# High and low parts for the mean squares, a swapped order of products, and VectorE's order at layer ends, in a four-layer fp32 transformer kernel

## What was changed

- In the hybrid layers ScalarE copies the squares `Xd` to a high part `sqh` (fp32r, in `xx[4]`), VectorE subtracts to get a low part `sql` (in `xx[5]`), and TensorE forms the sums of squares from two fp32r matmuls in place of one float32 matmul. `blk` is copied once to an fp32r tile. VectorE's subtraction stands ahead of the low parts that `ahead(m + 17)` makes.
- In `couple` the second group of features runs its low-part products first.
- In the neighbourhood attention VectorE computes `shares_na(6)` before `out_na(4)`, and `shares_na(7)` before the next low part of weights (`ahead`).
- At a hybrid layer's end VectorE does the last `add` before the low parts of `turn(s + 1, 0, 1)`.

```diff
--- before.py
+++ after.py
@@ -187,6 +187,7 @@
         rh_ = sb("rh", [128, 2])
         nw = sb("nw", [128, 4, 32])
         rb = sb("rb", [128, S])
+        blk = sb("blk", [128, 128], FR)
         xs = sb("xs", [128, 2, D], F32, 1024)
         xx = sb("xx", [128, NK, 2, S], FR)
         xh, xl = xx[:, :, 0, :], xx[:, :, 1, :]
@@ -358,6 +359,7 @@
         YOP = {4: (H["fce"][:, 0:2, :], H["fce"][:, 2:4, :]), 2: (H["fce"][:, 4:6, :], H["fqa"][:, :, :]),
                0: (H["fg3"][:, :, :], H["fg4"][:, :, :]), 6: (xx[:, 6, :, :], xx[:, 7, :, :])}
         YOP = {c: tuple(flat(v) for v in vs) for c, vs in YOP.items()}
+        sqh, sql = flat(xx[:, 4, :, :]), flat(xx[:, 5, :, :])
         NPA, NTA = ([AN[n + str(h)] for h in range(2)] for n in ("npA", "ntA"))
         DPA, DTA = ([AD[n + str(h)] for h in range(2)] for n in ("dpA", "dtA"))
 
@@ -509,17 +511,26 @@
 
                 h4 = wh[m % RING][:, :].rearrange("p (j c n) -> p j c n", j=2, c=NK)
                 l4 = wl[m % RING][:, :].rearrange("p (j c n) -> p j c n", j=2, c=NK)
-                for j, b in enumerate(banks):
-                    claim(b)
+                def high(j, b, start):
                     t_.wait_ge(*hi.of(m))
                     for c in range(NK):
                         for t in range(2):
                             t_.wait_ge(*ax.of("hi", s, t, c))
                             t_.wait_ge(*vx.of("lo", s, t, c))
-                        mul(P[b][:, :], h4[:, j, c, :], flat(xx[:, c, :, :]), c == 0, False)
+                        k = mul(P[b][:, :], h4[:, j, c, :], flat(xx[:, c, :, :]), start and c == 0, not start and c == NK - 1)
+                    return k
+
+                def low(j, b, start):
                     t_.wait_ge(*lo.of(m))
                     for c in range(NK):
-                        k = mul(P[b][:, 0:S], l4[:, j, c, :], xh[:, c, :], False, c == NK - 1)
+                        k = mul(P[b][:, 0:S], l4[:, j, c, :], xh[:, c, :], start and c == 0, not start and c == NK - 1)
+                    return k
+
+                for j, b in enumerate(banks):
+                    claim(b)
+                    one_, other = (low, high) if j else (high, low)
+                    one_(j, b, True)
+                    k = other(j, b, False)
                     k.then_inc(*mm.up(("part", m, j), *([("piece", m)] if j else ())))
                     held[b] = [(sig, "sum", s, *names, j)]
                     if j == 0 and between is not None:
@@ -1210,8 +1221,10 @@
                         flush(0)
                     if i == 5:
                         claim(7)
-                        t_.wait_ge(*ah.of("sq", s))
-                        mul(P[7][:, :], cst_("blk", 128), Xd[:, :], True, True).then_inc(*th.up(("blk", s)))
+                        t_.wait_ge(*ah.of("sqh", s))
+                        mul(P[7][:, :], blk[:, :], sqh, True, False)
+                        t_.wait_ge(*vh.of("sql", s))
+                        mul(P[7][:, :], blk[:, :], sql, False, True).then_inc(*th.up(("blk", s)))
                         held[7] = [(ah, "ln", s)]
                     if t == 0 and i == 15:
                         turn(s + 1, 0, 0)
@@ -1538,6 +1551,7 @@
             def dil():
                 b0 = BASE[2]
                 a.wait_ge(*s_cst.of(0))
+                a.on.activation(blk[:, :], cst_("blk", 128), ACT.Copy).then_inc(*ah.up("blk"))
                 ahead(b0 + 5)
                 enter(2)
                 for z in range(3):
@@ -1761,6 +1775,9 @@
                 flush(0)
                 a.wait_ge(*vh.of("sc", s, 1))
                 a.on.activation(Xd[:, :], c2, ACT.Square).then_inc(*ah.up(("sq", s)))
+                a.wait_ge(*ah.of("sq", s))
+                a.wait_ge(*mm.of("piece", m + 14))
+                a.on.activation(sqh, Xd[:, :], ACT.Copy).then_inc(*ah.up(("sqh", s)))
                 ahead(m + 18)
                 a.wait_ge(*th.of("blk", s))
                 a.on.activation(Xd[:, :], P[7][:, :], ACT.Ln, bias=eps, scale=1.0).then_inc(*ah.up(("ln", s)))
@@ -2148,10 +2165,9 @@
                     if i == 0:
                         scores_na(6)
                         scores_na(7)
+                        shares_na(6)
                         out_na(4)
                         out_na(5)
-                    if i == 2:
-                        shares_na(6)
                         shares_na(7)
                     if i == 7:
                         out_na(6)
@@ -2470,6 +2486,8 @@
                 short(0)
                 short(1)
                 flush(0)
+                v.wait_ge(*ah.of("sqh", s))
+                v.on.tensor_tensor(sql, Xd[:, :], sqh.bitcast(F32), ALU.subtract).then_inc(*vh.up(("sql", s)))
                 ahead(m + 17)
                 v.wait_ge(*ah.of("sr", s))
                 v.wait_ge(*vh.of("sc", s, 1))
@@ -2485,8 +2503,8 @@
                 turn(s + 1, 0, 0)
                 add(s, 1, 0, banks, 1.0)
                 turn(s + 1, 1, 0)
+                add(s, 1, 1, banks, 1.0)
                 turn(s + 1, 0, 1)
-                add(s, 1, 1, banks, 1.0)
 
             v.wait_ge(*s_ident.of(0))
             v.wait_ge(*s_prm.of(0))
```

## What the kernel has to compute

```python
# first block: layer 0 neighbourhood attention, layer 1 dilated attention
x = x + rms_norm(attention(rms_norm(x, g1)), g2)
x = x + rms_norm(swiglu(rms_norm(x, g3), w_gate, w_up, w_down), g4)

# second block, two layers: half feed-forward, hybrid mixing, half feed-forward
x = x + 0.5 * swiglu(rms_norm(x, ffn1_norm), ...)
proj = rms_norm(x, mix_norm) @ w_in
y = concat([gla(...), fox(...), ssd(...), short_conv(...)])   # 256 features each
x = x + y @ w_out
x = x + 0.5 * swiglu(rms_norm(x, ffn2_norm), ...)

def short_conv_mixer(b_gate, c_gate, val, conv_w, out_norm):
    y = b_gate * causal_depthwise_conv(c_gate * val, conv_w)
    return headwise_rms(y, out_norm, 64)    # mean square over each group of 64 features
```

## The kernel as it stood

| what | us |
|---|---|
| median of 3 runs | 1749.2 (1749.16 to 1751.05) |
| the profiled execution's own time | 1750.58 |
| its span | 1748.8 |
| TensorE busy | 1740.1 (100%) |
| VectorE busy | 1228.1 (70%) |
| ScalarE busy | 987.8 (56%) |
| GpSimd busy | 110.5 (6%) |
| moved by DMA | 314.73 MB, mean 180 GB/s |

### Profiler output for the unedited kernel

One profiled execution on the slowest core, in us unless ns is written; L12 is line 12 of the kernel. 1 busy time (PEld: TensorE's weight loads), 2 busy tenths in 40 slices (PEclk: granted clock), 3 DMA queues, 4 the chain that ended last, 5 costly groups with the idle time before them and its releaser, 6 DMA issues.

```text
span 1748.8 us, 25505 instructions
## 1 busy us (share of the span) xinstructions
PE 1740.1 (100%) x10100; PEld 1496.2 (86%) x10100; DVE 1228.1 (70%) x1897; ACT 987.8 (56%) x1580; POOL 110.5 (6%) x191
## 2 busy tenths in 40 slices
PE   9999999999999999999999999999999999999999
PEld 7878888888888888888888888888888888888887
DVE  5877765668886777467756787775587648878763
ACT  6666554545555655365545666554565447656551
POOL 2000000702210000000001010000000001100000
PEclk9999999999999999999999999999999999999999
DMA  9445564644443556545554345556455534336561
GB/s 334 167 161 202 186 227 167 225 174 163 147 157 121 191 186 219 195 161 193 190 195 148 121 148 190 196 189 216 145 209 186 211 138 170 126 145 217 193 217 73
DMA packets 45352, 314.73 MB, mean 180 GB/s; under 512 B 5024, under 2 KB 5536, under 8 KB 8240
## 3 DMA queue, kind: packets, MB, share of 16 engines
q1 hardware_dynamic: 44912, 312.54, 49.6%
q10 hardware_dynamic: 288, 0.52, 0.1%
q0 software_dynamic: 32, 0.03, 0.0%
HBM read 312.03 MB, written 1.05 MB: 179 GB/s over the span
## 4 chain that ended last, share of the span: by engine, by line
PE 97%; DVE 1%; DMA 1%; ACT 0%; issue 0%; SPq 0%
PE P L431 95%; PE P L438 1%; PE P L731 1%; DMA raw<-w_all 1%; DVE wl L1804 0%; ACT xx L1283 0%; DVE npA L2063 0%; PE P L1161 0%; PE P L1081 0%; PE P L632 0%; DVE xx L1839 0%; PE P L446 0%; PE P L1027 0%; DVE xs L1859 0%; ACT wh L1255 0%
## 5 line engine op out<-in xcount | busy, mean ns | idle before, releaser
L1804 DVE TENSOR_TENSOR wl<-raw,wh 128x2048 fp32r<-128x2048 f32 x287 | 656.8, 2294 | 184.3 <-ACT wh L1255 165.1
L1255 ACT ACTIVATE wh<-raw 128x2048 fp32r<-128x2048 f32 x291 | 552.3, 1901 | 193.2 <-PE P L431 172.2
L431 PE MATMUL P<-xx,wh 128*128 128x512 f32 (+2 forms) x2800 | 652.0, 385 | 0.0
L431 PEld LDWEIGHTS P<-xx,wh 128*128 128x128 f32 (+1 forms) x2800 | 503.2, 188 | 97.3 <-issue 1.7
L431 PEld LDWEIGHTS P<-xx,wl 128*128 128x128 f32 x2688 | 344.2, 191 | 12.5
L431 PE MATMUL P<-xx,wl 128*128 128x256 f32 x2688 | 350.6, 283 | 0.0
L1384 ACT ACTIVATE ft<-P 128x256 f32<-128x256 f32 x240 | 90.2, 383 | 229.2 <-PE P L431 229.2
L431 PE MATMUL P<-wh,fhh 128*128 128x512 f32 x528 | 206.2, 390 | 0.0
L431 PE MATMUL P<-wh,fhl 128*128 128x512 f32 x528 | 205.5, 389 | 0.0
L431 PE MATMUL P<-wl,fhh 128*128 128x512 f32 x528 | 205.5, 389 | 0.0
L1967 DVE TENSOR_TENSOR fg<-P,ft 128x256 f32<-128x256 f32 x240 | 101.8, 424 | 121.0 <-ACT ft L1384 115.5
(11 more groups left out here) (326 smaller groups left out, 1461.0 us busy)
## 6 DMA issues: line engine op xcount, KB each, us to landing
raw<-w_all SPq DMA_DIRECT2D x289, 1024.0 KB, 4.8
nB<-rpb SPq DMA_DIRECT2D x4, 512.0 KB, 7.1
raw<-w_all SPq DMA_DIRECT2D x2, 512.0 KB, 6.7
xs<-x_in SPq DMA_DIRECT2D x1, 1024.0 KB, 8.3
fgb<-post SPq DMA_DIRECT2D x2, 512.0 KB, 5.7
out<-xs SPq DMA_DIRECT2D x4, 256.0 KB, 2.0
C<-cst SPq DMA_DIRECT2D x1, 769.0 KB, 8.2
ntm<-x_in ACTq DMA_DIRECT2D x2, 256.0 KB, 3.6
```

The source lines that it names most:

```text
L431: return t_.on.matmul(o, l, r, start=start, stop=stop, skip_group_check=True)
L1255: a.on.activation(o, i, ACT.Copy).then_inc(*hi.up((m,)))
L1804: v.on.tensor_tensor(o, i, h.bitcast(F32), ALU.subtract).then_inc(*lo.up(m))
```

## Expected

The prediction took TensorE to bound the kernel almost everywhere, so only its own work and few waits count; 1.2 + 0.7 + 0.4 = 2.3 us saved gave 1746.9 us, down 0.13%, range 1745.2 to 1749.3.

## Measured

Run time stayed within half a per cent, down by 0.17%.

The changed kernel takes 1747.34 us (median of 16 runs, 1745.97 to 1748.61) and the kernel before 1750.33 us in the same comparison (16 runs). The ratio is 0.9983 with a 95% interval of 0.9977 to 0.9989: about 3.0 us faster, between 1.9 and 4.0. The predicted time was 1746.9 us from a kernel before of 1749.2, a gain of 2.3. The kernel before was measured 1.1 us slower in this comparison than in the three runs the prediction started from, and the gain came out 0.7 us larger than forecast. That the predicted and the measured time lie within 0.4 us of each other is therefore in part luck; the gain is what can be compared.

What follows compares the result with a forecast made beforehand.

Steps and rivals of the forecast that it cites:

- The first attention: At its end TensorE waits, about 96.4 to 97.53, for shares behind a low part; making them earlier saves 1.2 us.
- Low-part products first: In 42 couples, two changes each between wide and narrow products fall away, at an estimated 0.005 us: 0.4 us saved.
- Hybrid ends: At hybrid layers' ends, transposes wait about 0.35 us, twice, for an add standing behind low parts: 0.7 us saved.
- Mean squares: Hybrid layers: two fp32r products save 0.4 us in each of two layers, but delayed VectorE work cancels it: nothing gained.
- 0.9 to spare: In the hybrid layer, VectorE's adds of 1056.47 to 1057.75 had 0.9 us to spare before the transposes at 1058.64.

## Looking back

### Why the prediction was right, with two terms sized too small

**The main cause of the outcome.** The kernel became about 3.0 us faster (ratio 0.9983 [0.9977, 0.9989], 1750.33 to 1747.34 us). About half of it is VectorE's order at the end of the first attention: TensorE's distance from the last product before the transposes of the shares to the first one behind them fell from 2.09 to 0.59 us, and with that order alone put back it was 2.11 again and the ratio to the kernel before 0.9994 [0.9985, 1.0004]. From the first long stretch of products to the end, putting it back cost 1.38 us.

**The first attention: right, sized at 1.2, measured 1.50.** The prediction said that the shares waited behind a low part of weights which is not needed for several us. That is what happened; the low part moved from 94.51 to 96.70 and no product waited for it. The term that was short is the wait inside the four transposes. The prediction counted about 1.13 us ahead of them, which leaves less than 0.1 for their second half. By the distances of starts the part ahead gave 1.16 us (from 1.39 to 0.23), and the transposes themselves went from 0.70 to 0.36 us up to the next product, which gave 0.34.

**Low-part products first: right in direction, sized at 0.4, measured about 0.9.** The prediction took 0.005 us for each change between products of 512 and of 256 columns that falls away, two in each of 42 couples. The rows it had read lie inside a block of wide products and show nothing of its border. Three couples with their attention work went from 20.15 to 20.06 us, 0.03 a couple, and back to 20.15 with the order put back, which cost 0.87 us from the long stretch to the end. The step that missed is this term: its price was too low and its count too high. In five half couples with nothing between them (14.14 us from 33.40 to 47.54 before, 14.10 from 34.17 to 48.27 after) four changes fell away for 0.04 us, so 0.010 each. Where attention work stands between the halves, fewer changes fall away, and two half couples between such work still took 0.04 us less for the one that did (5.69 us from 48.70 to 54.39 before, 5.65 from 49.43 to 55.08 after). The stretches with the ten couples of the hybrid layers gained only 0.03 and 0.06 us, so nearly all came from the 32 couples of the attention layers. Why a border costs this was not tested: at each one the width and the kind of weights, high or low part, change together.

**Hybrid ends: right, sized at 0.7, measured 0.8 to 0.9.** The prediction was that TensorE's last transposes of a hybrid layer wait for an add that stands behind low parts. The last add no longer stands behind four low parts of operands. The distance over the layer's last transposes fell from 6.93 and 6.86 to 6.45 us in the two layers; with the add put back alone it was 6.83 in both, and nothing was given back behind it.

**Mean squares: right that nothing is gained and where it is lost, but the working did not give that result.** The prediction was that VectorE's extra work, 1.3 us of it, pushes the adds behind the moment at which TensorE wants them. Two fp32r matmuls take 0.48 us where the float32 one takes 0.87. The Trainium skill, "FP8 and Floating Point Precision", section "TensorE Precision Notes", says that true FP32 makes four passes through the array; the trace agrees in size, 0.87 us against the 0.23 of one fp32r product of the same shape, 3.8 times as long, though it records only two instructions for it. The 0.4 us saved were lost about 12 us later: VectorE waits 0.58 us for ScalarE's copy, then subtracts, and so makes the next low part of weights about 1.3 us later; the raw buffer is freed later, the load into it lands later, its high and low parts follow, and the adds that the layer's transposes need end at 1056.87 to 1057.5 where TensorE wants them at 1056.7. It lost 0.43 us there, and another 0.08 at the low part of operand 6. The prediction's own terms (adds 1.3 us late, TensorE 0.4 earlier, 0.9 to spare) would have given a wait of 0.8 us and a loss of 0.4 a layer, not nothing; that the count of nothing held is partly luck. The term that was wrong is the 0.9 to spare. It set the end of the second add against the start of the eight transposes, while only the last four of them read what that add writes. In the kernel before these last four started at about 1059.0, so the second add had about 1.3 us to spare and the first, which ended at about 1057.15, about 1.5: with these the terms give a wait of about 0.4, as measured. With the float32 matmul put back the kernel had no such wait and was 0.13 us shorter from the long stretch to the end. With the subtraction moved behind that low part of weights, and the block product one step of the output product later, the wait was gone, and 0.52 and 0.51 us came back in the two layers, 0.83 us in the whole kernel (1745.51 us, ratio 0.9979 [0.9970, 0.9989]).

**The sum.** The prediction had 1.2 + 0.7 + 0.4 = 2.3 us. The parts put back one by one give 1.38 (shares) + 0.76 (the adds' places, 0.38 in each layer) + 0.87 (order of products), less about 0.1 for the mean squares: 2.9 us. The aligned traces give 3.36 us from the long stretch to the end, and the times 1.9 to 4.0. The difference between 2.9 and 3.36 is in part a load in the second hybrid layer of the kernel before: VectorE stood idle 1.59 us there for the high part made from it (ScalarE had waited 2.57 us for the load), 0.42 in the kernel with the float32 matmul put back, and the stretch took 21.48 us instead of 21.22. The prediction left such variation out of its sum. The remaining 0.2 us were not traced.

**How the parts were read.** Nearly all of this happens while TensorE counts as 100% busy. The Trainium skill, "Trainium Kernel Development and Optimization", section "Performance Expectations", calls matmul busy time a bad metric for how close a kernel is to its roofline, because matmuls are pipelined. The trace agrees that it hides headroom: busy time reads 100% in both kernels. The recorded waits hide a part as well: the view of waits shows 1.0 us for the shares and 0.4 for the adds, while the distances between starts show 1.50 and, for the adds alone, 0.76.

### What to carry to other kernels

When a faster matmul needs operands from another engine, follow that engine's program behind the new instruction as far as the next place where the matmul engine needs it: here a subtraction of 0.69 us and the 0.58 us that VectorE waited for its operand, ahead of a buffer-freeing instruction, returned as a wait of 0.43 us about 12 us later. With the subtraction behind that instruction the same arithmetic took 0.36 us a layer less than the float32 matmul (20.86 against 21.22). An operand needed soon goes ahead of a long instruction whose result is needed late, and the price of a wait is read from the distance between the starts on either side of it. In a kernel of this length compare stretches aligned at the same instruction, since the start alone moved by 2 us between executions.

### What the runs showed that I had not expected

- A change between a stream of wide high-part products and one of narrow low-part products cost about 0.010 us in a run of couples with nothing between them, even with the engine never idle; 16 wide products in a row take 3.65 us from start to start (423.41 to 427.06 in the changed kernel's timeline), two blocks of eight with narrow ones between 1.84 each.
- Where the chain ran through a load, TensorE's time depended on how long that load took. The same piece took 4.76 us in the changed kernel's execution and 5.39 in that with the last add put back, and the stretch up to the transposes' end, which lies ahead of that add, took 0.64 us longer.
- The start up to the first long stretch took 14.93 to 16.90 us in seven profiled executions whose instructions are the same up to there.
